# Six norms of a two-layer streaming encoder: who adds up the last tile of squares

## The chip, the cores and the metric

The kernel runs on one core of one Trainium2 chip. The metric is device time in microseconds (us) of one execution. The engines are TensorE (PE in the profile, with its weight loads as PEld), VectorE (DVE), ScalarE (ACT), GpSimd (POOL) and SyncE (SP), which issues the large transfers.

## The reference, cut to what matters

One inference step of a two-layer encoder, in fp32, on 256 prompt tokens and 64 sample tokens (320 in all) with a model width of 1024. Each layer is a mixer (attention in layer 0, a matrix memory in layer 1), a gated feed-forward part with 4096 hidden units and a gated per-layer input. Each layer has four root-mean-square norms, before and after the mixer and before and after the feed-forward part:

```python
def rmsnorm(x, g):
    xf = x.astype(jnp.float32)
    y = xf * lax.rsqrt(jnp.mean(xf * xf, axis=-1, keepdims=True) + EPS)
    return (y * g.astype(jnp.float32)).astype(x.dtype)
...
        h = rmsnorm(x, prm['ln_mix_pre'][i])
...
        x = x + rmsnorm(mix, prm['ln_mix_post'][i])
...
        f, cs = conv_ffn(rmsnorm(x, prm['ln_ffn_pre'][i]), ...)
...
        x = x + rmsnorm(f, prm['ln_ffn_post'][i])
```

What matters here is the mean over the 1024 features: for each token a sum of 1024 squares.

## The kernel before, in words

All activations are kept turned: features lie on the 128 partitions, in eight tiles of 128 features, and the 320 tokens (T) lie along the row. Weights come in units of 128x1024 numbers. Each unit is loaded by SyncE, copied to a high part by ScalarE (`hi`, L1265), and the rest is formed by VectorE (`lo`, L1603); four units are in flight. TensorE multiplies each unit in 24 matmuls of 320 columns (L683, L684, L685 in `block3`). The order of the work is written out by hand for each engine; the engines meet at semaphores, and each engine works its own list strictly in order.

A norm goes like this. ScalarE squares tile j of the eight into `sqb[:, j, :]` (L1342, L1278, L1479 or L1550) and raises `sq`. GpSimd, or VectorE for the first norm, adds tiles into one base tile (`add_squares`, L396 ff., the add at L407) and raises `sq_added` after each. TensorE then sums over the partitions: `tile_sums` (L720) takes a tile of squares as weights in three pieces of 128 tokens and multiplies by a column of ones, which gives three columns of sums in bank 4. In the trace these are six matmuls of 128x1 for one tile. `stats` (L727) is the end of that: it waits for the adds, sums the base tile, waits for the eighth square and sums the eighth tile; then it raises `sq_sum`. ScalarE takes the root (`root`, L1270), VectorE the reciprocal (`inverse_root`, L1612), and TensorE spreads the result over the partitions (`spread_rms`, L739), some work later than `stats`. VectorE then uses it.

The eight norms are called mixpre, mixpost, ffnpre and ffnpost, with the layer's number. What stands around `stats` in TensorE's list:

- mixpre0: between blocks 2 and 3 of unit 3 of the attention input; the spread comes four blocks later. VectorE does the adds, between `lo(3)` and `lo(4)` of the weights (L1770).
- mixpost0 and mixpost1: right behind the last output unit (L1165). The eighth square is that of the unit just multiplied (L1479). Behind it come transposes and small products (layer 0) or `prompt_state` (layer 1), then the spread.
- ffnpre0 and ffnpre1: three tiles are summed directly on TensorE within `ahead` (L702), and tiles 3 to 6 through the base tile, tile 7 by itself.
- ffnpost0 and ffnpost1: right behind the last `down` unit (L1207); the eighth square is again that of the unit just multiplied (L1550). Behind it `ple_blocks(4, 6)`, the spread, `ple_blocks(6, 8)` and `ahead`.
- mixpre1: behind `ahead` for the first two units of the recurrent input (L1055). The spread comes with unit 2.

GpSimd's list has the adds of mixpre1 at L621, of mixpost at L638, of ffnpre at L641 and of ffnpost at L671. Behind those of ffnpost0 stand the fills and state loads of layer 1 (L599 to L619); behind those of mixpost stands the signal `scratch_out` (L640), which ScalarE and VectorE wait for once the feed-forward part starts.

Of the kernel before, what the change touches and what calls it, by code (L numbers as in the profile page):

```python
# [23 lines left out]
KT = D // P  # L24
# [132 lines left out]
NORMS = {f"{stage}{l}": 4 * l + i for l in range(2) for i, stage in enumerate(("mixpre", "mixpost", "ffnpre", "ffnpost"))}  # L157
# [2 lines left out]


DIRECT = 3
ADDED = {stage: range(DIRECT + 1 if stage.startswith("ffnpre") else 1, KT - 1) for stage in NORMS}


def added(stage, n):

    return sum(len(ADDED[s]) for s in NORMS if NORMS[s] < NORMS[stage]) + n

# [6 lines left out]
def encoder_step(nc, I, O):  # L176
    ctx = ExitStack()
    with ctx:
# [5 lines left out]
        def sem(name):  # L184

            if name not in made:
                made[name] = ctx.enter_context(nc.semaphore(name))

            return made[name]
# [5 lines left out]
        base = nc.sbuf_base - ARENA  # L195
# [204 lines left out]
        def add_squares(eng, ops, stage):  # L400

            base = ADDED[stage][0] - 1
            for n, j in enumerate(ADDED[stage]):
                eng.wait_ge(sem("sq"), 8 * NORMS[stage] + j + 1)
# [271 lines left out]
        def _(pe):  # L676
# [43 lines left out]
            def tile_sums(j, first, last=False):  # L720

                for t, c in enumerate((0, P, T - P)):
                    m = mmul(bank[4][:, t:t + 1], sqb[:, j, c:c + P], ones[:, 0:1], start=first and t == 0, stop=last, skip_group_check=True)  # L723
                if last:
                    m.then_inc(sem("sq_sum"), 1)

            def stats(stage):  # L727

                base = ADDED[stage][0] - 1
                pe.wait_ge(sem("sq_added"), added(stage, len(ADDED[stage])))  # L730
                tile_sums(base, base == 0)
                pe.wait_ge(sem("sq"), 8 * NORMS[stage] + KT)
                tile_sums(KT - 1, False, True)

            def spread_rms(stage):

# [130 lines left out]
            def input_attention():  # L867
# [3 lines left out]
                def norm_steps(k):  # L871

                    if k == 3:
                        stats("mixpre0")
                    elif k == 7:
                        spread_rms("mixpre0")
# [169 lines left out]
            def input_recurrent():  # L1046
                for e in recurrent_events():
                    name, a = e[0], e[1:]
                    if name == "unit":
                        if a[0] == 0:  # L1050
                            ahead([UNITS["in1"], UNITS["in1"] + 1], [gid("in1", 0), gid("in1", 1)], hH, hL, *prenorm_waits("mixpre1"))
                        elif a[0] > 1:
                            in_unit(1, a[0], rms_at("mixpre1", 7) if a[0] == 2 else None)
                    elif name == "stats":
                        stats("mixpre1")  # L1055
                    elif name == "narrow":
                        narrow(1)
# [77 lines left out]
            for l in range(2):  # L1135
# [27 lines left out]
                if l == 1:  # L1163
                    pe.wait_ge(sem("C_new"), MH)
                stats(f"mixpost{l}")  # L1165
                if l == 1:
                    prompt_state(0)
# [956 lines left out]
```

## Time and profile before

| | before |
|---|---|
| median of 3 runs | 1067.69 us (1065.82 to 1068.09) |
| the profiled execution | 1068.11 us, its span 1066.3 us |
| PE busy | 1055.2 us (99% of the span) |
| DVE busy | 670.1 us (63%) |
| ACT busy | 549.2 us (52%) |
| POOL busy | 202.9 us (19%) |
| granted TensorE clock, mean | 0.998 |

Busy is the union of an engine's instructions. The granted clock is the share of full speed (2.4 GHz) that TensorE got; 0.50 is 1.2 GHz. A matmul's duration contains its way through the array, and neighbours overlap: the pace of a stream is read from the distance of two starts.

### The profile page before, as it was taken

The numbers are of one execution on the slowest core, as the hardware profiler recorded it, in microseconds if no ns is written. First come the engines' busy times: TensorE is split into PE (matmuls) and PEld (weight loads), VectorE is DVE, ScalarE is ACT, GpSimd is POOL, SyncE is SP. The second block draws the span as 40 slices with busy tenths as digits, with TensorE's granted clock in tenths as the row PEclk, the third lists the DMA queues.
The fourth block names the chain that finished last, engine by engine and source line by source line (L and its number), as shares of the span: only waits on it lengthen the run. The fifth ranks groups of instructions, "written<-read, shape, count | busy, mean of one in ns | idle before, by whom it ended". The sixth has DMA issues, their size and how long they took to land.

```text
span 1066.3 us, 20339 instructions
## 1 busy us (share of the span) xinstructions
PE 1055.2 (99%) x7321; PEld 1041.8 (98%) x7321; DVE 670.1 (63%) x1232; ACT 549.2 (52%) x943; POOL 202.9 (19%) x322
## 2 busy tenths in 40 slices
PE   9999999999999999999999999999999999999998
PEld 9889999999999999999999999999999999999998
DVE  6877457777777753334976765667777777433365
ACT  5565475555555543335666545655555555333353
POOL 2300022222332220002200102212223332110000
PEclk9999999999999999999999999999999999999999
DMA  9632253555555554545455345375555554555532
GB/s 248 161 100 83 86 158 108 158 165 165 143 156 143 152 153 146 157 144 159 118 154 134 101 122 136 97 134 168 161 154 150 146 157 144 151 145 154 157 101 70
DMA packets 285326, 150.39 MB, mean 141 GB/s; under 512 B 7840, under 2 KB 282232, under 8 KB 285272
## 3 DMA queue, kind: packets, MB, share of 16 engines
q1 hardware_dynamic: 283736, 146.30, 48.9%
q0 software_dynamic: 1392, 3.30, 1.0%
q8 instruction: 37, 0.61, 0.3%
q14 instruction: 17, 0.14, 0.1%
q10 hardware_dynamic: 144, 0.05, 0.0%
HBM read 145.54 MB, written 4.08 MB: 140 GB/s over the span
## 4 chain that ended last, share of the span: by engine, by line
PE 97%; ACT 1%; DVE 1%; issue 0%; DVEq 0%; ACTq 0%
PE bank L683 27%; PE bank L685 27%; PE bank L684 27%; PE bank L710 3%; PE bank L713 1%; PE bank L723 1%; PE bank L1117 1%; PE bank L764 1%; PE bank L1019 1%; PE bank L980 1%; PE bank L1158 0%; PE bank L739 0%; PE bank L1160 0%; PE bank L1159 0%; ACT wh L1265 0%
## 5 line engine op out<-in xcount | busy, mean ns | idle before, releaser
L1603 DVE TENSOR_TENSOR wl<-raw,wh 128x1024 fp32r<-128x1024 f32 x270 | 332.5, 1232 | 249.8 <-ACT wh L1265 247.7
L683 PE MATMUL bank<-hH,wh 128*128 128x320 f32 x1280 | 399.5, 312 | 0.0
L684 PE MATMUL bank<-hL,wh 128*128 128x320 f32 x1280 | 395.6, 309 | 0.0
L685 PE MATMUL bank<-hH,wl 128*128 128x320 f32 x1280 | 395.6, 309 | 0.0
L1265 ACT ACTIVATE wh<-raw 128x1024 fp32r<-128x1024 f32 x270 | 284.5, 1055 | 164.7 <-PE bank L685 151.2
L683 PEld LDWEIGHTS bank<-hH,wh 128*128 128x128 f32 x1280 | 240.6, 188 | 0.7 <-issue 0.4
L684 PEld LDWEIGHTS bank<-hL,wh 128*128 128x128 f32 x1280 | 240.6, 188 | 0.2
L685 PEld LDWEIGHTS bank<-hH,wl 128*128 128x128 f32 x1280 | 240.5, 188 | 0.0
L683 PE MATMUL bank<-hidden_hi,wh 128*128 128x320 f32 x720 | 223.5, 310 | 0.5 <-ACT mix L1480 0.5
L684 PE MATMUL bank<-hidden_lo,wh 128*128 128x320 f32 x720 | 222.5, 309 | 0.0
L685 PE MATMUL bank<-hidden_hi,wl 128*128 128x320 f32 x720 | 222.5, 309 | 0.0
L683 PEld LDWEIGHTS bank<-hidden_hi,wh 128*128 128x128 f32 x720 | 135.2, 188 | 0.9 <-ACT mix L1480 0.8
L684 PEld LDWEIGHTS bank<-hidden_lo,wh 128*128 128x128 f32 x720 | 135.2, 188 | 0.0
L685 PEld LDWEIGHTS bank<-hidden_hi,wl 128*128 128x128 f32 x720 | 135.2, 188 | 0.0
L657 POOL TENSOR_TENSOR fb<-cv,us 128x256 f32<-128x256 f32 x64 | 44.3, 692 | 322.5 <-DVE us L2052 198.3
L407 POOL TENSOR_TENSOR sqb<-sqb 128x320 f32<-128x320 f32 x36 | 37.8, 1050 | 238.0 <-ACT sqb L1550 146.2
L1535 ACT ACTIVATE cv<-cv 128x322 f32<-128x322 f32 x64 | 30.4, 474 | 100.6 <-DVE cv L2047 100.6
L2047 DVE SCALAR_TENSOR_TENSOR cv<-gp,PC,cv 128x322 f32<-128x322 f32 x128 | 70.6, 551 | 7.7
L1539 ACT ACTIVATE hidden_hi<-fb 128x320 f32 (+1 forms) x64 | 30.2, 472 | 79.4 <-POOL cs L661 79.4
L661 POOL COPY cs<-gp 128x4 f32 x64 | 62.9, 983 | 0.0
L2056 DVE TENSOR_TENSOR hidden_lo<-fb,hidden_hi 128x320 f32 (+1 forms) x64 | 31.4, 490 | 44.2 <-ACT hidden_hi L1539 44.2
L1532 ACT ACTIVATE cv<-gp,PC 128x322 f32<-128x322 f32 x64 | 42.2, 659 | 16.0 <-DVE gp L2039 15.6
(356 smaller groups left out, 1007.2 us busy)
## 6 DMA issues: line engine op xcount, KB each, us to landing
raw<-in_w_ffn_up SPq DMA_DIRECT2D x128, 512.0 KB, 4.1
raw<-in_w_ffn_down SPq DMA_DIRECT2D x64, 512.0 KB, 4.0
raw<-in_w_rec_in SPq DMA_DIRECT2D x24, 512.0 KB, 3.9
raw<-in_w_att_in SPq DMA_DIRECT2D x18, 512.0 KB, 5.0
raw<-in_w_ple_gate SPq DMA_DIRECT2D x16, 512.0 KB, 4.0
raw<-in_w_att_out SPq DMA_DIRECT2D x8, 512.0 KB, 3.6
raw<-in_w_rec_out SPq DMA_DIRECT2D x8, 512.0 KB, 4.0
raw<-in_w_ple SPq DMA_DIRECT2D x4, 512.0 KB, 3.5
```

The source lines that it names most:

```text
L407: ops.tensor_tensor(sqb[:, base, :], sqb[:, base, :], sqb[:, j, :], ALU.add).then_inc(sem("sq_added"), 1)
L657: g.tensor_tensor(fb[:, s, 0:TP], cv[:, s, 0:TP], us[:, s, 0:TP], ALU.mult)
L661: g.tensor_copy(dst, tail).then_inc(sem(f"f{l}"), 1)
L683: mmul(out, a, rh[:, k, :], start=first, stop=False)
L684: mmul(out, a, rl[:, k, :], start=False, stop=False)
L685: m = mmul(out, b, rh[:, k, :], start=False, stop=last)
L710: mmul(gbank(gi)[:, 0:T], w[:, u % R, k * P:(k + 1) * P], rh[:, k, :], start=w is wh and k == 0, stop=False)
L1265: A(wh[:, u % R, :], raw[:, u % R, :], ACT.Copy).then_inc(hi_ready, 1)
L1532: A(cv[:, s, :], gp[:, s, 2:T + 4], ACT.Identity, scale=PC[:, l, bass.ds(j + 64, 1)], bias=PC[:, l, bass.ds(j + 96, 1)]).then_inc(sem(f"cv ...
L1603: V.tensor_tensor(wl[:, u % R, :], raw[:, u % R, :], wh[:, u % R, :].bitcast(F32), ALU.subtract).then_inc(lo_ready, 1)
L2047: V.scalar_tensor_tensor(out=cv[:, s, :], in0=gp[:, s, tap:tap + T + 2], scalar=PC[:, l, bass.ds(j + 32 * tap, 1)], in1=cv[:, s, :], op0=A ...
L2056: V.tensor_tensor(FL[:, bass.ds(j, 1), :].rearrange("p a t -> p (a t)"), fb[:, s, :], FH[:, bass.ds(j, 1), :].rearrange("p a t -> p (a t)" ...
```

## The change

The list of added tiles, `ADDED`, runs to tile 7 instead of tile 6 in the six norms other than ffnpre. `add_squares` therefore issues one more add in each of them, waiting for the eighth square (and for the add before it). `stats` waits for that add, sums the base tile with `last` set, and leaves out the wait for the eighth square and the sum of the eighth tile. The two ffnpre norms stay.

```diff
 DIRECT = 3
-ADDED = {stage: range(DIRECT + 1 if stage.startswith("ffnpre") else 1, KT - 1) for stage in NORMS}
+WHOLE = ("mixpre0", "mixpre1", "mixpost0", "mixpost1", "ffnpost0", "ffnpost1")
+ADDED = {stage: range(DIRECT + 1 if stage.startswith("ffnpre") else 1, KT if stage in WHOLE else KT - 1) for stage in NORMS}
...
                 base = ADDED[stage][0] - 1
                 pe.wait_ge(sem("sq_added"), added(stage, len(ADDED[stage])))
-                tile_sums(base, base == 0)
-                pe.wait_ge(sem("sq"), 8 * NORMS[stage] + KT)
-                tile_sums(KT - 1, False, True)
+                tile_sums(base, base == 0, stage in WHOLE)
+                if stage not in WHOLE:
+                    pe.wait_ge(sem("sq"), 8 * NORMS[stage] + KT)
+                    tile_sums(KT - 1, False, True)
```

## Rows read from the trace of the kernel before

**Rows 1.** The page: busy time; clock in 40 slices (tenths); chain by engine.
```profile
PE 1055.2 (99%) x7321; PEld 1041.8 (98%) x7321; DVE 670.1 (63%) x1232; ACT 549.2 (52%) x943; POOL 202.9 (19%) x322
...
PEclk9999999999999999999999999999999999999999
...
PE 97%; ACT 1%; DVE 1%; issue 0%; DVEq 0%; ACTq 0%
```
**Rows 2.** TensorE's waits, whole span: us in total, times, longest.
```profile
PE bank L1003 <- DVE cv L1849: 0.9, 1, 0.9
PE bank L1233 <- DVE xT L2086: 0.7, 1, 0.7
PE bank L683 <- ACT mix L1480: 0.5, 1, 0.5
PE bank L710 <- ACT hidden_hi L1560: 0.5, 2, 0.2
```
**Rows 3.** Line 723, whole span: count, duration in ns (min, median, max), starts.
```profile
L723 PEld LDWEIGHTS bank<-ones,sqb x132: 186/192/192, 24.1 to 1026.2; 128*128 128x128 f32 x132
```
**Rows 4.** Timeline at mixpost0: start us, us, engine, line.
```profile
147.37 0.44 ACT L1479 ACTIVATE sqb<-bank 128x320 f32<-128x320 f32 x1 [1.72 <-PE bank L685]
...
147.88 0.88 POOL L407 TENSOR_TENSOR sqb<-sqb 128x320 f32<-128x320 f32 x1 [2.64 <-ACT sqb L1479]
...
150.54 1.57 PEld L723 LDWEIGHTS bank<-ones,sqb 128*128 128x128 f32 x12
...
150.89 0.44 ACT L1479 ACTIVATE sqb<-bank 128x320 f32<-128x320 f32 x1 [0.20 <-PE bank L685]
...
151.96 0.39 PEld L945 LDWEIGHTS bank<-ident,kplain 128*128 128x128 f32 x3
...
152.88 0.18 DVE L1612 RECIPROCAL rcol<-ms 128x3 f32<-128x3 f32 x1 [2.45 <-ACT ms L1270]
...
154.52 0.78 PE L739 MATMUL bank<-ident,rcol 128*128 128x128 f32 x6
```
**Rows 5.** Timeline at ffnpost0.
```profile
499.98 1.57 PEld L723 LDWEIGHTS bank<-ones,sqb 128*128 128x128 f32 x12
...
500.33 0.44 ACT L1550 ACTIVATE sqb<-bank 128x320 f32<-128x320 f32 x1 [2.40 <-PE bank L685]
```
**Rows 6.** Timeline at mixpre0.
```profile
19.88 3.48 DVE L407 TENSOR_TENSOR sqb<-sqb 128x320 f32<-128x320 f32 x6
...
24.22 1.39 PE L723 MATMUL bank<-ones,sqb 128*128 128x1 f32 x12
25.48 0.39 PE L683 MATMUL bank<-hH,wh 128*128 128x320 f32 x1
```
**Rows 7.** Timeline at mixpre1.
```profile
533.88 1.30 POOL L407 TENSOR_TENSOR sqb<-sqb 128x320 f32<-128x320 f32 x1 [1.92 <-ACT sqb L1278]
...
539.77 0.45 ACT L1278 ACTIVATE sqb<-xT 128x320 f32<-128x320 f32 x1
...
541.60 1.45 PEld L723 LDWEIGHTS bank<-ones,sqb 128*128 128x128 f32 x12
...
544.74 0.18 DVE L1612 RECIPROCAL rcol<-ms 128x3 f32<-128x3 f32 x1 [3.15 <-ACT ms L1270]
...
546.16 0.78 PE L739 MATMUL bank<-ident,rcol 128*128 128x128 f32 x6
```
**Rows 8.** Timeline of TensorE from 35 to 42 us.
```profile
35.57 0.82 PE L748 MATMUL bank<-ident,petok 128*128 128x128 f32 x6
...
38.54 0.93 PE L980 MATMUL bank<-kdup,mix 64*128 64x128 f32 x8 [2.04 <-DVE kcdup L1836]
...
40.28 1.49 PE L748 MATMUL bank<-ident,petok 128*128 128x128 f32 x6
```
**Rows 9.** Stretches: bounds, length, busy of PE, PEld, DVE, ACT, POOL, then granted clock.
```profile
39.50:40.00 0.50, 0.50 (x3) 0.50 (x4) 0.01 (x1) 0.00 (x0) 0.00 (x0) 0.50 1.07 323
...
42.50:43.00 0.50, 0.50 (x4) 0.50 (x4) 0.35 (x2) 0.50 (x4) 0.00 (x0) 0.63 0.00 0
```

## The prediction, made before the changed kernel was run

> **What bounds the kernel now.** I read the page first, then TensorE's waits, then the timeline around each of the eight places where line 723 runs. TensorE is busy 99% of the span and holds 97% of the chain that ended last [rows 1]; the reader is to see that nothing else has a share worth naming. Its waits are few: behind the start the longest is 2.04 us at L980 [rows 8], and the ones after 150 us (L1233, L683, L710) come to 0.7 + 0.5 + 0.5 = 1.7 us [rows 2]. So a microsecond that TensorE loses or saves is a microsecond of the end, but for what those few waits can take up.
>
> **What is removed.** One `tile_sums` in six norms. Line 723 has 132 weight loads [rows 3]: six for each tile, so 22 tiles, of which six go. The price of a tile: at mixpre0 twelve matmuls start at 24.22 and the next stream at 25.48, 1.26 us, so 0.63 us a tile with nothing waiting [rows 6]. At mixpost0 the same twelve take from 150.54 to 151.96, 1.42 us, so there is already about 0.15 us of waiting in them for the eighth square [rows 4]. ffnpost0 is the like: the square starts 0.35 us behind the first load there (500.33 - 499.98) [rows 5], as at mixpost0 (150.89 - 150.54) [rows 4]; mixpost1 and ffnpost1 repeat this pair of rows with the same distance, so four sites are alike.
>
> **What is added where the eighth square comes last: four sites.** At mixpost0 the square ends at 150.89 + 0.44 = 151.33 [rows 4]. Before, TensorE could start on it at once, and used the time until then for the base tile. Now nothing can be summed before the last add. GpSimd starts 147.88 - (147.37 + 0.44) = 0.07 us after a square, and an add with VectorE idle takes 0.88 us [rows 4]. VectorE is idle here until the reciprocal at 152.88 (its row shows 2.45 us of idle time), so I take 0.88. The release of TensorE by GpSimd isn't in the rows; the nearest is that of GpSimd by ScalarE just given, 0.07 us. Bounds: nothing, and twice that; I take 0.07. The sum: 151.33 + 0.07 + 0.88 + 0.07 = 152.35, plus one tile of 0.63 is 152.98, where the next stream began at 151.96. That is +1.0 us. The other three sites have the same distances, and GpSimd stands free in front of each: 4 x 1.0 = +4.0 us. With the bounds of the release, and an add of 0.88 or at most the 1.30 that one took beside VectorE [rows 7], a site costs 0.95 to 1.5 us (3.8 to 6.0 in all).
>
> Nothing hides it. Behind the wait in TensorE's list stands all the rest; the root, the reciprocal and the spread keep their distances to `sq_sum`, so the spread, which had 154.52 - (152.88 + 0.18) = 1.46 us in hand [rows 4], keeps that too, and the shift goes on whole. Behind the added instruction on GpSimd stand at ffnpost0 the fills of layer 1, now some 1.3 us later and needed only some 40 us on, and at mixpost `scratch_out`, needed some 15 us on: nothing. ScalarE's root and VectorE's reciprocal wait 1.0 us longer with a weight split and the copies behind them, all used by a TensorE that is as late. Nothing. SyncE's transfers wait for the splits only, and shift with them.
>
> **The two sites where the square is old.** At mixpre0 VectorE's six adds end at 23.36 at 0.58 a piece (3.48/6); a seventh ends at 23.94, before TensorE comes at 24.22 [rows 6]. Saved: 0.63 us. The weight split behind it (`lo(4)`) is 0.58 us later; its unit comes two units on. At mixpre1 the eighth square ends at 540.22; the add starts at 540.29. With VectorE busy beside it such an add took 1.30 us [rows 7], so it ends at 541.59 with TensorE due at 541.60, and the release makes a wait of 0.1 us: 0.5 us saved. Were it 0.88 it would be 0.6. The root there stands behind weight copies of ScalarE and stays at its place; the spread had 1.2 us in hand (546.16 against the reciprocal's end at 544.92) [rows 7] and keeps 0.6. Together 1.1 us. Part may be taken up by the waits for VectorE at L1003 and for ScalarE at L683 [rows 2], so 0.3 to 1.25; I take 1.1.
>
> **The clock.** The row that troubles me: TensorE has nothing in front of 38.54 for 2.04 us, behind a set of small transposes [rows 8], and from 39.5 to about 42.9 (0.63 is the mean of its half slice) its granted clock is 0.50, which is 1.2 GHz [rows 9]. In that stretch six transposes take 1.49 us, which take 0.82 at 35.57 [rows 8], so a fall costs about 3.4 x (1 - 0.82/1.49) = 1.5 us. The new stall at each of the four sites has nothing to run from about 150.7 to 152.35, 1.7 us, and the six matmuls behind it stream one column each (128x1 in the summed line), so that little runs in 2.3 us. Before, the same places had 1.4 us of that, and the page's clock shows nine tenths or more in every slice [rows 1]. The new stalls lie between what held the clock and what lost it. From none to four falls, 0 to +6.1 us; nearest in length is the row that fell, but it stood behind transposes and before narrow matmuls. I take one or two of four, +2.3 us.
>
> The Trainium skill, TensorE: Matmul & The Clock Gate, "Why this matters for your kernels", asks only for gaps longer than any of these before the clock falls. By it the term is zero and the time 1070.6. The trace, with a fall behind 2.04 us, doesn't agree, so I don't lean on it, but it is the first rival.
>
> **The sum.** 4.0 - 1.1 + 2.3 = +5.2 us against the profiled execution's 1068.11 (span 1066.3 and 1.8 around it): 1073.3. The median of the runs shown is 0.4 lower than that execution, so for a median 1072.9 us. One run shown has 1065.82; the 2.3 us between it and the profiled one is about what the fall near 39.5 us costs, which suggests that such falls come and go with the execution.
>
> **The rivals.**
> 1. *Stalls without falls.* For it: 1.7 us is less than 2.04 us, and the stretches of 1.4 us and the wait of 0.9 us [rows 2] kept the clock. Then 1067.7 + 2.9 = 1070.6.
> 2. *Falls at three or four sites.* For it: all four are alike to 0.1 us, so what trips one may trip all. Then 1067.7 + 2.9 + 4.6 or 6.1 = 1075.2 or 1076.7.
> 3. *The early fall goes (not slower).* The place is the wait at 36.5 us: TensorE comes 0.6 us earlier out of mixpre0, and in front of that wait, so its place among the activity changes. If the clock now stays 1.00 behind it, 1.5 us come back, and with no fall at the four sites the time is 1067.7 + 2.9 - 1.5 = 1069.1, within 0.2% of before. It decides at 39.5 us: a granted clock of 1.00 there. Against it: the wait hangs on VectorE work that follows TensorE's own, so it moves with it and stays 2 us long.
> 4. *The stalls come back in later waits.* Room is 1.7 us at most [rows 2]; then 1068.9. Against it: those waits are for work that follows TensorE itself.
>
> For faster outright the added wait would have to be short: a site costs about 0.1 us plus the add, and the break-even of 1.1 us over four sites is an add of some 0.2 us, while the quickest one in the rows is VectorE's 0.58 a piece.
>
> **How the numbers follow.** Forecast (one or two falls) 0.45; no fall 0.27; three or four 0.14; early fall gone 0.07; stalls given back 0.05; something else 0.02. Predicted 1072.9. The range goes from 1069.9, under the no-fall case with a cheap release, to 1076.2, which leaves out the fourth fall and some of the third: together with the two small rivals some 0.2 is outside. About 0.2% (2.1 us) is what a measurement of this kernel can tell from no change. Slower by more: 0.86, the first three cases nearly whole. Within: 0.11, rivals 3 and 4 with an edge of no-fall. Faster: 0.03.
>
> **What would show it.** Line 723 with 96 weight loads instead of 132. POOL L407 with 41 adds and DVE L407 with 7. In TensorE's waits a new row, L723 waiting for POOL sqb L407, four times about 1.5 us. At the two mixpre sites no wait over 0.1 us. In the stretches behind 152, 503, 676 and 1028 us the granted clock at 0.50 for one or two of them, and elsewhere the same distances as before. Wrong would be: no such wait row; an add far from 0.88 us; TensorE waits after 150 us shrinking by more than 0.5 us; or 0.50 at none or at all four.

## The result and the profile after

| | before | after |
|---|---|---|
| median, 11 runs each | 1066.33 us (1065.74 to 1068.09) | 1072.32 us (1068.91 to 1074.12) |
| profiled execution, its span | 1068.11, 1066.3 us | 1072.22, 1070.3 us |

The ratio is 1.0052, with an interval of 1.0042 to 1.0063: the change makes the kernel 0.5% slower. The prediction was 1072.9 us.

The page after. Lines behind the change stand one to three higher in all kernels from here on: L723 is now L724, L407 is L408.

```profile
PE 1053.3 (98%) x7285; PEld 1039.1 (97%) x7285; DVE 671.3 (63%) x1233; ACT 549.9 (51%) x943; POOL 207.2 (19%) x327
...
PE 93%; issue 3%; ACT 1%; DVE 1%; POOL 1%; DVEq 0%; POOLq 0%; ACTq 0%
```

TensorE's busy time fell by 1.9 us (36 matmuls less, some 3.6 us, against a second stretch at half clock in this execution, which made it busy longer), GpSimd's rose by 4.3 us, and TensorE's share of the chain fell from 97% to 93% [rows 1]: less work on the bounding engine, and a longer kernel. TensorE's waits after (us in total, times, longest) tell where it went:

```profile
PE bank L724 <- POOL sqb L408: 5.9, 4, 1.6
...
PE bank L982 <- DVE kcdup L1838: 2.0, 1, 2.0
PE bank L1005 <- DVE cv L1851: 0.9, 1, 0.9
PE bank L1235 <- DVE xT L2088: 0.7, 1, 0.7
PE bank L684 <- ACT mix L1482: 0.5, 1, 0.5
```

One row is new; the others shown are as they were [rows 2, rows 8]. The counts of line 724 (its weight loads) and of the add's line 408:

```profile
L724 PEld LDWEIGHTS bank<-ones,sqb x96: 186/192/338, 24.1 to 1030.2; 128*128 128x128 f32 x96
```
```profile
L408 POOL TENSOR_TENSOR sqb<-sqb x41: 856/879/1682, 133.9 to 1028.8; 128x320 f32<-128x320 f32 x41
L408 DVE TENSOR_TENSOR sqb<-sqb x7: 486/493/493, 19.9 to 23.4; 128x320 f32<-128x320 f32 x7
```

The timeline at mixpost0 after, to lay beside [rows 4]:

```profile
150.68 0.86 POOL L408 TENSOR_TENSOR sqb<-sqb 128x320 f32<-128x320 f32 x1 [2.64 <-ACT sqb L1481]
...
151.58 0.95 PEld L724 LDWEIGHTS bank<-ones,sqb 128*128 128x128 f32 x6 [1.72 <-POOL sqb L408]
...
152.27 0.69 PEld L947 LDWEIGHTS bank<-ident,kplain 128*128 128x128 f32 x3
```

GpSimd's add ends at 151.54 and TensorE's first weight load starts 0.04 us later. The price of a site is plainest at ffnpost0, where the clock held: from the start of the eighth square to TensorE's next stream it was 501.51 - 500.33 = 1.18 us before, and is 504.26 - 502.14 = 2.12 us after, 0.94 us more; at mixpost1 and ffnpost1 it is 1.00 and 0.94 us more. The clock of the same execution, by stretches (bounds, length, busy of PE, PEld, DVE, ACT, POOL, granted clock):

```profile
36.00:39.00 3.00, 1.14 (x10) 0.83 (x11) 2.82 (x9) 0.32 (x1) 0.94 (x2) 1.00 0.99 279
39.50:42.50 3.00, 3.00 (x14) 3.00 (x13) 2.75 (x15) 3.00 (x12) 0.00 (x0) 0.50 0.12 33
149.00:152.00 3.00, 1.54 (x12) 1.28 (x10) 0.70 (x1) 2.75 (x5) 0.86 (x1) 1.00 0.43 119
152.00:155.50 3.50, 3.50 (x17) 3.50 (x17) 1.30 (x2) 1.14 (x3) 0.00 (x0) 0.51 0.34 102
...
500.00:509.00 9.00, 7.53 (x53) 7.01 (x52) 4.33 (x8) 5.25 (x11) 6.34 (x15) 1.00 0.55 144
674.00:683.00 9.00, 7.45 (x46) 6.77 (x45) 3.90 (x6) 5.26 (x11) 0.86 (x1) 1.00 0.54 153
1027.00:1036.00 9.00, 7.53 (x53) 7.00 (x52) 4.29 (x10) 6.13 (x12) 0.86 (x1) 1.00 0.40 117
```

Two falls to 0.50 (1.2 GHz): the early one, as before [rows 9], and one behind the stall of mixpost0. At the other three sites the clock held. Other executions had other counts. Each slow stretch of about 3.4 us at half clock takes 3.4 x 0.5 / 1070 = 0.0016 off the mean clock, so the mean clock that every run lists tells about how many it had. The table calls each a fall, though one wait can bring two in a row (7 us, in the profiled executions of e1 and e8), and only a profiled execution shows where they lay:

| mean clock | falls (by the mean clock) | before | after |
|---|---|---|---|
| 1.000 | 0 | 1065.97 (10 of 33) | 1069.21 (2 of 11) |
| 0.998 | 1 | 1067.66 (23 of 33) | none |
| 0.997 | 2 | none | 1072.11 (4) |
| 0.995 | 3 | none | 1074.00 (5) |

(Medians in us; the 33 runs of before are those beside e1, e3, e4 and e5.) Before has no fall or one, after mostly two or three. The clock is not the whole of the spread: of the 17 runs of before beside the other four experiments two took 1067.94 us at a clock of 1.000 and one had 0.997, and five of all 50 took 1069.3 to 1069.6 us at 0.997 or 0.998. What makes most of these some 1.7 us longer than their clock explains is open.

### The profile page after: what moved, and what is told of

It is laid out like the page before. It is cut to its first block, busy times and chain, and to the rows that moved or that the text cites. A ratio compares the mean times of both kernels' runs of the same rounds, so it can differ in the third digit from the quotient of the medians.

```text
span 1070.3 us, 20279 instructions
## 1 busy us (share of the span) xinstructions
PE 1053.3 (98%) x7285; PEld 1039.1 (97%) x7285; DVE 671.3 (63%) x1233; ACT 549.9 (51%) x943; POOL 207.2 (19%) x327
## 4 chain that ended last, share of the span: by engine, by line
PE 93%; issue 3%; ACT 1%; DVE 1%; POOL 1%; DVEq 0%; POOLq 0%; ACTq 0%
PE bank L684 26%; PE bank L685 26%; PE bank L686 26%; PE bank L711 3%; PE bank L714 1%; PE bank L724 1%; PE bank L1119 1%; POOL sqb L408 1%; PE bank L766 1%; PE bank L1021 1%; PE bank L982 1%; PE bank L1160 0%; PE bank L1162 0%; PE bank L1161 0%; PE bank L741 0%
## 5 line engine op out<-in xcount | busy, mean ns | idle before, releaser
L684 PE MATMUL bank<-hH,wh 128*128 128x320 f32 x1280 | 399.8, 312 | 0.0
L684 PEld LDWEIGHTS bank<-hH,wh 128*128 128x128 f32 x1280 | 240.8, 188 | 0.7 <-issue 0.4
L684 PE MATMUL bank<-hidden_hi,wh 128*128 128x320 f32 x720 | 223.5, 310 | 0.5 <-ACT mix L1482 0.5
L684 PEld LDWEIGHTS bank<-hidden_hi,wh 128*128 128x128 f32 x720 | 135.2, 188 | 0.9 <-ACT mix L1482 0.8
L408 POOL TENSOR_TENSOR sqb<-sqb 128x320 f32<-128x320 f32 x41 | 42.1, 1026 | 267.6 <-ACT sqb L1552 172.6
```

What stands on the lines that cost most here:

```text
L408: ops.tensor_tensor(sqb[:, base, :], sqb[:, base, :], sqb[:, j, :], ALU.add).then_inc(sem("sq_added"), 1)
L684: mmul(out, a, rh[:, k, :], start=first, stop=False)
```

## The experiments

The theory: time = before + four waits of TensorE for an add behind the last square + two tiles less at mixpre + 1.6 us for each fall of the clock behind a long wait. The rivals are in the expectations. Runs of before stood beside each, and ratios are to them.

**e1, mixpre alone.** The changed kernel with

```diff
-WHOLE = ("mixpre0", "mixpre1", "mixpost0", "mixpost1", "ffnpost0", "ffnpost1")
+WHOLE = ("mixpre0", "mixpre1")
```

> Only the two mixpre norms have all eight tiles added; the four mixpost and ffnpost norms are as in the kernel before. Theory (what is saved is one tile's six matmuls, 0.6 us, where the square is old; what is lost is the wait of 1.46 to 1.55 us for GpSimd's add at the four sites): TensorE saves 0.63 us at mixpre0 and 0.5 us at mixpre1, so 1.1 us less than the kernel before at the same number of clock falls, and the wait L724 <- POOL is gone but for at most 0.1 us at mixpre1. Rival (the waits for VectorE at 73 us and for ScalarE at 653 us take the saving up): those two waits are longer by 0.6 and 0.5 us than the 0.94 and 0.51 us of before, and the time is that of before within 0.2 us.

Measured: 1066.29 us (11 runs), ratio 0.9991 (0.9982 to 1.0000). At a clock of 1.000 1065.22, 0.75 us under before's 1065.97. Two of the 11 had 0.996, less than any of the runs of before beside it. That lies between the theory's 1.1 and the rival's nothing. In the profiled execution the saving at mixpre1 is whole (0.59 us from the sum to the next stream, where two tiles took 1.26); that at mixpre0 was mostly lost, but in a wait that neither side had named, the one for the copied keys near 36 us:

```profile
PE bank L982 <- DVE kcdup L1838: 2.6, 1, 2.6
PE bank L1005 <- DVE cv L1851: 0.9, 1, 0.9
```

and the timeline in front of it:

```profile
34.61 1.06 ACT L1267 ACTIVATE wh<-raw 128x1024 fp32r<-128x1024 f32 x1 [2.14 <-DMA raw<-in_w_att_in]
...
35.70 1.23 DVE L1605 TENSOR_TENSOR wl<-raw,wh 128x1024 fp32r<-128x1024 f32 x1 [0.43 <-ACT wh L1267]
...
36.86 1.19 DVE L1838 COPY kcdup<-bank 64x128 f32<-64x128 f32 x4
```

The copies that TensorE waits for stand on VectorE behind a weight split, which waited for ScalarE, which waited for a transfer. In the profiled executions of before and of after the transfer was early enough and the wait stayed 2.04 us [rows 8]; here it came later, and TensorE waited 0.54 us longer. The two waits that the rival named, L1005 and L684, stayed at 0.9 and 0.5 us. Behind the longer wait the slow stretch was twice as long, and this was the slowest of the 11 runs (1068.50 us):

```profile
37.70:44.70 7.00, 6.51 (x29) 5.89 (x30) 5.75 (x25) 4.07 (x13) 0.00 (x0) 0.51 0.40 106
```

**e2, the four alone.** The changed kernel with

```diff
+WHOLE = ("mixpost0", "mixpost1", "ffnpost0", "ffnpost1")
```

> Only the two mixpost and the two ffnpost norms have all eight tiles added; the two mixpre norms are as before. Theory (the six sites add up: 0.98 us lost at each of four, 0.65 us saved at each of two): at a clock that never fell the time is before's 1066.0 plus 3.9, that is 1069.9, which is 0.7 to 1.3 us above the changed kernel's 1069.2 in the same class; waits for POOL four times, 1.46 us. Rival (the mixpre saving is lost to the early waits when something follows it, so nothing is left of it in the sum): 1069.2, like the changed kernel.

Measured: 1073.06 us (6 runs), ratio 1.0052 (1.0039 to 1.0064). None of the six had a clock of 1.000, where the expectation was stated; at 0.997 it is 1073.05 against 1072.11 for the changed kernel, 0.94 us, within the theory's 0.7 to 1.3 and not the rival's nothing. Two falls in its profiled execution lay behind ffnpost0 and ffnpost1, none behind the early wait, mixpost0 or mixpost1: where the clock falls changes, and the early fall need not be among them.

**e3, VectorE does the last add.** The changed kernel, where `add_squares` on GpSimd stops one tile short for the mixpost and ffnpost norms, and VectorE does that tile:

```diff
-                add_squares(pool, g, f"mixpost{l}")
+                add_squares(pool, g, f"mixpost{l}", "early")
...
+                add_squares(dve, V, f"mixpost{l}", "last")
                 inverse_root(f"mixpost{l}")
```

(and the same for ffnpost).

> As the changed kernel, but at the four mixpost and ffnpost sites VectorE, which is idle there, does the last add (0.49 us by itself at mixpre0) in place of GpSimd (0.88 us). Theory: TensorE's wait at each of the four shrinks by 0.39 to 0.45 us, from 1.46 to about 1.05 us, 1.7 us in all; and the stretch in which little streams shrinks from 2.3 to 1.9 us, so the granted clock falls at fewer of the four sites, a second gain of up to 1.5 us for each fall that is gone. Rival (the duration of the add doesn't matter, since a release over semaphores takes most of it): the wait stays above 1.3 us.

Measured: 1068.61 us (11 runs), ratio 1.0006 (0.9997 to 1.0015); 1066.75 at 1.000 (3 runs), 1068.80 at 0.998 (7), nothing lower. The waits and the timeline at mixpost0:

```profile
PE bank L725 <- DVE sqb L409: 4.3, 4, 1.1
```
```profile
150.77 0.49 DVE L409 TENSOR_TENSOR sqb<-sqb 128x320 f32<-128x320 f32 x1 [0.93 <-ACT sqb L1482]
...
151.31 0.83 PE L725 MATMUL bank<-ones,sqb 128*128 128x1 f32 x6 [1.05 <-DVE sqb L409]
```

The wait follows the add's length: 0.39 us shorter add, 0.41 us shorter wait, 1.6 us over four. With 1.05 us of wait no execution shows more than one fall, which is what before mostly has too; its profiled one has it behind the early wait (2.6 us here) and 1.00 behind all four sites. So most of the loss came with GpSimd's slower add and the falls behind it (at a clock of 1.000 the changed kernel is 3.2 us over before, this one 0.8), and even the faster engine is no gain.

**e4, the stall filled.** In `stats` of the changed kernel, ahead of the wait:

```diff
+                if "post" in stage:
+                    for i in range(FILL):
+                        mmul(bank[4][:, 64:64 + P], ones[:], ident[:], start=True, stop=True)
                 pe.wait_ge(sem("sq_added"), added(stage, len(ADDED[stage])))
```

with FILL = 7.

> As the changed kernel, but in front of TensorE's wait at the four mixpost and ffnpost sites it multiplies ones by the identity seven times (fourteen matmuls of 128 columns, 0.11 us each, 1.5 us) into unused columns; nothing reads them. The time of the wait is filled and not shortened. Theory (the stall costs its own length, and besides the clock falls behind it at one to three of the four sites, 1.5 us each): executions have at most the early fall at 39 us, so they lie at about 1069 to 1070.7 us instead of 1068.9 to 1074.1, and the granted clock is 1.00 behind all four sites. Rival (the stalls cost more than their length in another way, say in the restart of the stream or in ScalarE and VectorE behind it, and the clock is a symptom): the times stay at 1072 with a clock of 1.00.

Measured: 1070.15 us (11 runs), ratio 1.0023 (1.0013 to 1.0032); 1068.56 at 1.000 (5 runs), 1070.53 at 0.998 (6), nothing lower. TensorE at mixpost0, and the granted clock there and at ffnpost0:

```profile
149.86 1.72 PE L734 MATMUL bank<-ident,ones 128*128 128x128 f32 x14
151.50 0.83 PE L725 MATMUL bank<-ones,sqb 128*128 128x1 f32 x6
```
```profile
153.00:157.00 4.00, 4.00 (x34) 4.00 (x33) 2.44 (x5) 2.65 (x8) 0.00 (x0) 1.00 0.39 111
500.00:508.00 8.00, 7.99 (x59) 7.63 (x59) 3.98 (x8) 5.92 (x12) 6.89 (x17) 1.00 0.58 165
```

From 674 to 685 and from 1027 to 1038 us, behind the other two sites, the clock is 1.00 too. The sum starts no earlier than it could, nothing useful was added, and yet the median is 2.2 us under the changed kernel's, and no run had more than one fall where nine of 11 had two or three: falls at the four sites are a cost of their own, and they go when the wait is filled with matmuls. The range, 1068.2 to 1071.2 us, is a little wider than the 1069 to 1070.7 expected. What is left, 1068.56 - 1065.97 = 2.6 us, is the plain length: 3.9 lost at the four sites, 1.3 saved at mixpre.

**e5, work in front of the wait.** All eight tiles added in the mixpre and mixpost norms, ffnpost as before, and TensorE's order at mixpost changed:

```diff
-                stats(f"mixpost{l}")
                 if l == 1:
                     prompt_state(0)
                     prompt_state(1)
+                    stats(f"mixpost{l}")
                     prompt_state(2)
+                    prompt_state(3)
+                    spread_rms(f"mixpost{l}")
...
                     turn_tok("kt", 0)
                     turn_tok("kt", 1)
-                    ple_blocks(0, 2)
+                    ple_blocks(0, 1)
+                    stats(f"mixpost{l}")
+                    ple_blocks(1, 2)
```

(in layer 0 the other three transposes then stand ahead of the spread).

> All eight tiles are added in both mixpre and both mixpost norms; the two ffnpost norms are as in the kernel before. In the mixpost norms TensorE takes work that stood between the sum and the spread (two transposed tiles and one small product in layer 0, two of the state products in layer 1, 1.6 to 1.8 us) ahead of the wait for the last add, and work from behind the spread ahead of the spread. Theory (the add costs nothing where TensorE has 1.6 us of work to put in front of the wait): no wait for POOL at mixpost, 0.63 us plus the 0.15 us of waiting for the square saved at each of two sites, with mixpre 2.6 us less than the kernel before at the same number of clock falls. Rival (the spread then waits for the root and the reciprocal, or the first h tile of ahead comes late): a new wait of 0.5 us or more at L741 or L711 eats the gain, and the time is that of e1.

Measured: 1065.42 us (11 runs), ratio 0.9986 (0.9977 to 0.9995); at 1.000 1063.97 (2 runs), 2.0 us under before, where 2.6 were expected. No wait for POOL is among TensorE's waits. From the sum's slot to `ahead` mixpost0 took, before, 157.88 - 150.69 = 7.19 us; here:

```profile
147.92 0.49 PE L947 MATMUL bank<-ident,kplain 128*128 128x128 f32 x3
...
149.56 0.83 PE L724 MATMUL bank<-ones,sqb 128*128 128x1 f32 x6
...
154.69 0.41 PE L711 MATMUL bank<-hH,wh 128*128 128x320 f32 x1
```

6.8 us, some 0.4 saved and not 0.78: the sum came 0.1 us late for its slot, and `ahead` had small pauses. Where the rest of the missing 0.6 us went is open.

**e6, the copies of the keys first.** e5 with the weight split behind the copies on VectorE:

```diff
-                        if i > 4:
+                        if i > 4 and i != 5:
                             lo(i + R if i > 6 else i + R - 1)
...
                     elif name == "cache":
                         cache_in(i)
+                        if i == 4:
+                            lo(8)
```

> As e5_behind_work, and VectorE copies the doubled cached keys (kcdup, which TensorE waits for near 36 us) ahead of a weight split of 1.2 us instead of behind it. Theory (the saving at mixpre0 is kept or lost by the wait in front of the first scores: the split in front of the copies waits for ScalarE and so for a weight transfer, which comes at its own time): the wait at L982 falls from 2.04 to 2.6 us to about 0.8, the time falls by 1.2 to 1.8 us against e5 at the same clock, and with under 1 us of idle time the granted clock falls nowhere, so all executions lie within some 0.7 us, near 1062.5. Rival (the wait is for something else at once behind kcdup, GpSimd's spread queries or the doubled keys): the wait keeps 1.5 us or more.

Measured: 1063.14 us (6 runs, 1062.96 to 1063.65), ratio 0.9958 (0.9945 to 0.9970), all at 1.000 or 0.999. This version beats both kernels: before by 0.4%, the changed one by 0.9%. The wait:

```profile
35.16 1.19 DVE L1841 COPY kcdup<-bank 64x128 f32<-64x128 f32 x4
...
36.49 0.93 PE L982 MATMUL bank<-kdup,mix 64*128 64x128 f32 x8 [0.90 <-DVE kcdup L1841]
```

At the same clock (1063.06 against 1063.97 us) it gains 0.9 us on e5, a little under the 1.2 to 1.8 expected, and its times lie near 1063.1 and not 1062.5; the rest of its gain is that the clock doesn't fall.

**e7, the early wait of before filled.** The kernel before, and ahead of the first scores

```diff
                 if s:
                     pe.wait_ge(sem("s_moved"), 5 * s)
+                else:
+                    for i in range(9):
+                        mmul(bank[4][:, 0:P], ones[:], ident[:], start=True, stop=True)
```

> The kernel before with the early wait at 36.5 us filled: TensorE multiplies ones by the identity nine times (eighteen matmuls of 128 columns, 1.96 us) into an unused bank ahead of the first scores; nothing reads them. Theory (the two classes of the kernel before, 1066.0 and 1067.7, differ by one fall of the clock in that wait): all executions are at 1066.0 with a clock of 1.000. Rival (the two classes come from when weights land, and the clock follows it): both classes stay, 1.7 us apart.

Measured: 1066.00 us (12 runs) against 1067.82 for the 17 runs of before beside it, ratio 0.9991 (0.9982 to 1.0000). Of the 12, nine lie from 1065.83 to 1066.39, and three at 1067.12, 1067.51 and 1069.55, the last with 0.998. The filled stretch in its profile:

```profile
36.00:38.00 2.00, 1.97 (x20) 1.81 (x18) 1.93 (x6) 1.06 (x1) 1.02 (x2) 1.00 1.10 280
38.00:42.00 4.00, 4.00 (x33) 3.67 (x34) 3.44 (x16) 2.17 (x10) 0.00 (x0) 1.00 0.51 141
```

So the upper class of before is in the main the early fall: filling the wait moved nine of 12 runs to the lower class. It is not all of it. "All executions" was too much, two of the three odd runs were slow at a clock of 0.999 and 1.000, and so were two runs of before (1067.94 us at 1.000). That second cause stays open.

**e8, a second add in each stall.** The changed kernel with, in `add_squares`,

```diff
+                if "post" in stage and j == KT - 1:
+                    ops.tensor_tensor(sqb[:, 1, :], sqb[:, 1, :], sqb[:, 2, :], ALU.add)
```

> As the changed kernel, but at the four sites GpSimd does one more add of two used tiles ahead of the last one (0.88 us); nothing reads it. Theory (a stall costs its length on the path, and the clock falls the more surely the longer it is): each wait is 2.34 instead of 1.46 us, 3.5 us in all, and the clock falls at three or four of the four sites instead of at one or two, so an execution has 1072.7 us plus 1.5 for each fall, 1077.2 to 1080. Rival (whether the clock falls depends on where the site stands, not on its length): the number of falls stays between none and two, and the times at 1072.7 to 1076.

Measured: 1080.47 us (6 runs), ratio 1.0097 (1.0069 to 1.0124). Three runs at 0.991 (1081.4 to 1081.8), one at 0.992 (1079.50), and two at 0.998 (1073.85 and 1073.91). Waits and clock of the profiled one:

```profile
PE bank L726 <- POOL sqb L410: 9.2, 4, 2.4
```
```profile
149.00:158.00 9.00, 6.72 (x54) 6.46 (x53) 3.58 (x8) 6.01 (x14) 1.68 (x2) 1.00 0.44 125
503.00:510.00 7.00, 6.64 (x27) 6.64 (x28) 1.85 (x4) 2.62 (x5) 6.71 (x19) 0.52 0.48 134
680.60:687.60 7.00, 6.48 (x18) 5.48 (x19) 1.31 (x2) 1.03 (x3) 0.38 (x1) 0.51 0.42 120
1038.90:1042.50 3.60, 3.60 (x17) 3.60 (x17) 1.46 (x3) 1.85 (x4) 0.00 (x0) 0.53 0.31 92
```

The length adds nearly as expected (9.2 us of waits for 5.9; the added add took 0.82 us and not 0.88). For the falls neither side is right alone: in most executions the slow time is much more, and in two places it is twice the single stretch, 7 us, as in e1 behind its longer wait, yet two of six executions had hardly any, and in the profiled one mixpost0, with a wait of 2.3 us, kept 1.00. A longer wait makes a fall likelier and not certain.

## Why the prediction was right

- *The tile's price, 0.63 us.* Right. After, the six matmuls at mixpre0 and the stream behind them:

```profile
24.21 0.72 PE L724 MATMUL bank<-ones,sqb 128*128 128x1 f32 x6
24.80 0.39 PE L684 MATMUL bank<-hH,wh 128*128 128x320 f32 x1
```

0.59 us for one tile, where two took 1.26 [rows 6].
- *Four sites, +1.0 us each.* Right, 0.94 to 1.00 at the three where the clock held: square, 0.07, add of 0.86 to 0.88, 0.04 for the release (taken as 0.07), one tile. The row L724 <- POOL says 5.9 us for four, 1.47 each, where "about 1.5" stood. Nothing hid it; the later waits are the same to 0.1 us, so rival 4 is out. e4 and e3 bear out the plain sum: at 1.000 the first is 2.6 us over before, the second 0.8.
- *mixpre1, -0.5 us.* Too careful. I let the add last 1.30 us beside VectorE [rows 7]; it took 0.89 and TensorE didn't wait at all. The first line is of the kernel before, the others of the one after:

```profile
533.22 1.22 DVE L1603 TENSOR_TENSOR wl<-raw,wh 128x1024 fp32r<-128x1024 f32 x1
...
543.08 0.89 POOL L408 TENSOR_TENSOR sqb<-sqb 128x320 f32<-128x320 f32 x1 [1.92 <-ACT sqb L1280]
543.14 1.91 DVE L1605 TENSOR_TENSOR wl<-raw,wh 128x1024 fp32r<-128x1024 f32 x1
544.37 0.78 PEld L724 LDWEIGHTS bank<-ones,sqb 128*128 128x128 f32 x6
```

The add of 1.30 us had started at 533.88, in the middle of a split that kept its 1.22 us. The eighth starts 0.06 us ahead of the split, and now the split is the one stretched, 1.91 us against its usual 1.22; e1 shows the same pair of 0.89 and 1.91 us. Nothing waited for the split. In these pairs the one that started second was the longer one, which I had not asked of the rows. So both mixpre sites together give 1.3 and not 1.1 us in the profiled execution. Part of mixpre0's share can go again, as the bounds 0.3 to 1.25 allowed, but not in the waits that I named for it: it goes in the one at L980 (L982 after), of which the prediction said that it moves with TensorE and stays 2 us long. It did in the profiled executions of after, e2 and e5, and was 2.6, 2.6 and 2.3 us in those of e1, e3 and e4.
- *One or two falls, +2.3 us.* Right in mechanism, and near in size. If each run after with a fall had the early one too, which only the profiled one shows, five had two more, four had one more, and two had none. Without that assumption: 2.1 falls a run after against 0.5 to 0.7 before, 1.4 to 1.6 more, where the term took 1.5. e4 takes them away, and in e3 a wait of 1.05 us brings no more of them than before has. A fall costs 1.7 us by the classes of before, 1.5 to 1.9 by those of after, where 1.5 was used. (The 2.3 us between two runs of before, which the prediction took for one fall, are more than any of these.) It is the largest uncertain term and was guessed between two rows; that it came out is partly luck, as the spread from 1068.9 to 1074.1 of one and the same kernel shows. The time at no fall, 1069.2 (2 runs), is 0.6 us over the 2.6 that e4 gives for the plain sum; whether that is more than the scatter of two runs is open.
- *The page on the clock.* The Trainium skill, TensorE: Matmul & The Clock Gate, "Why this matters for your kernels", asks for longer gaps than these before the clock falls. The trace after, with a fall behind a wait of 1.46 us, and e4 and e7, where filling waits of 1.5 and 2.0 us takes the falls away, say otherwise; the 1070.6 that went with it lies outside what most runs took.
- *Rival 3.* The early fall is in the profiled execution, so there it did not go. But it comes and goes with the execution in both kernels: ten of 33 runs of before and two of 11 after had no fall, and e2's profiled one has none there.
- *The base.* The median of before was taken at 1067.7 from three runs; over 11 it is 1066.33, because its two classes are mixed by chance. The absolute time came out within 0.6 us, but the step was 6.0 us and not the 5.2 of the sum: a base 1.4 us too high and a step 0.8 us too small partly cancel, and that is luck. Against before's class with one fall (1067.66) the step is 4.7 us, and from one profiled execution to the other, with one fall more, 4.1.

## What to carry to other kernels

Here, taking work from the bounding engine was a loss where the helper's result stood on that engine's own next step: count from the last input to the consumer's first instruction, not the engines' busy times. An add of 0.88 us did not pay for six matmuls of 0.6 us that could start at once; it did at mixpost in e5, where 1.6 us of other work fits in front of the wait. And a wait on TensorE like these of 1.46 us should be priced twice, once for its length and once for a clock that may fall behind it; at 1.05 us the second price did not show.

## What was unexpected of the hardware

- The clock fell in some executions behind waits of 1.46 us (with 0.6 us of one-column matmuls after them), which cost some 1.6 us each, about as much as the wait. At 1.05 us no execution had more than one fall. By its mean clock the same binary shows zero, two or three falls, and its times lie in levels 1.5 to 3 us apart; the mean granted clock to three digits sorts most runs. Comparing runs of one class gave differences under 1 us that the medians blur.
- Behind stalls of 2.3 us (e8, two places) and 2.6 us (e1) the slow stretch was 7 us, twice the others; yet behind one of 2.3 us, at mixpost0 in e8, the clock held.
- VectorE's split stretched from 1.22 to 1.91 us beside a GpSimd add that had started 0.06 us earlier and kept its 0.89 us; where the split had started first, the add was the one stretched (1.30 us).
